# A low-rank gate product spread over four column groups of TensorE, and sample query rows spread by two row groups

**Trace summary.** One profiled execution on the slowest core, in us unless ns is written; L12 is line 12 of the kernel. 1 busy time (PEld: TensorE's weight loads), 2 busy tenths in 40 slices (PEclk: granted clock), 3 DMA queues, 4 the chain that ended last, 5 costly groups with the idle time before them and its releaser, 6 DMA issues.

```text
span 969.5 us, 16932 instructions; the slowest of 8 cores (962.2 to 969.5 us)
## 1 busy us (share of the span) xinstructions
PE 894.3 (92%) x5884; PEld 528.6 (55%) x5911; DVE 414.3 (43%) x949; ACT 454.7 (47%) x807; POOL 174.5 (18%) x227
## 2 busy tenths in 40 slices
PE   1687999998899899999889999999999999999996
PEld 0464887786676533333335556655566556555564
DVE  2344645745745477665675113221121222223345
ACT  2244544645564556656556332333335333335543
POOL 2169346247455100000010000000000000000000
PEclk9988999999999999999999999999999999999999
DMA  7993745302113866556569303140043100001112
GB/s 149 185 197 57 136 127 87 131 24 66 34 57 60 153 185 184 143 158 169 175 114 164 72 1 61 27 88 1 1 87 50 38 1 1 1 1 77 77 77 121
DMA packets 27922, 85.73 MB, mean 88 GB/s; under 512 B 4256, under 2 KB 12736, under 8 KB 22848
## 3 DMA queue, kind: packets, MB, share of 16 engines
q0 software_dynamic: 9312, 42.03, 25.8%
q1 hardware_dynamic: 18528, 42.63, 12.9%
HBM read 113.34 MB, written 13.34 MB: 131 GB/s over the span
## 4 chain that ended last, share of the span: by engine, by line
PE 82%; DMA 5%; DVE 4%; ACT 4%; issue 3%; POOL 2%; DVEq 0%; ACTq 0%; POOLq 0%; SPq 0%
PE ps L363 77%; DMA wg<-wi_g 3%; DMA xT<-xp 2%; PE ps L585 1%; POOL wout L1688 1%; ACT sq L869 1%; PE ps L705 1%; ACT rst L869 1%; POOL rst L1681 1%; DVE hT L1294 1%; PE ps L832 1%; ACT ez L869 1%; PE ps L725 0%; ACT L869 0%; DVE yH L1294 0%
## 5 line engine op out<-in xcount | busy, mean ns | idle before, releaser
L363 PE MATMUL ps<-hfT,wup 128*128 128x452 bf16 (+1 forms) x1280 | 227.4, 338 | 0.4 <-DVE hfT L1294 0.4
L363 PE MATMUL ps<-a,wdn 128*128 128x452 bf16 (+1 forms) x1280 | 227.6, 337 | 0.0
L1621 DVE TENSOR_TENSOR xT<-ps,xT 128x452 f32<-128x452 f32 (+1 forms) x160 | 94.0, 588 | 297.5 <-PE ps L363 297.5
L363 PEld LDWEIGHTS ps<-hfT,wup 128*128 128x128 bf16 x1280 | 124.9, 98 | 99.0 <-issue 0.9
L363 PEld LDWEIGHTS ps<-a,wdn 128*128 128x128 bf16 x1280 | 124.2, 97 | 100.3
L869 ACT ACTIVATE rr<-ps 128x452 f32<-128x452 f32 (+1 forms) x160 | 82.0, 512 | 204.2 <-PE ps L363 203.7
L869 ACT ACTIVATE a<-rr 128x452 bf16<-128x452 f32 (+1 forms) x160 | 87.5, 547 | 14.9 <-ACT rr L869 0.4
L363 PE MATMUL ps<-ex,B 128*128 128x512 bf16 x248 | 59.9, 381 | 1.6 <-issue 0.7
L363 PE MATMUL ps<-hm,A 128*128 128x512 bf16 x248 | 57.2, 380 | 1.7 <-DVE hm L1294 1.2
L1294 DVE SCALAR_TENSOR_TENSOR junk<-Kt,qb 128x256 bf16<-128x256 f32 x128 | 45.6, 421 | 8.7 <-ACT qb L1137 5.2
L869 ACT ACTIVATE sq<-xT 128x1024 bf16<-128x1024 f32 (+1 forms) x38 | 45.0, 1222 | 5.1 <-DMA xT<-xp 5.1
(11 more groups left out here) (216 smaller groups left out, 1130.7 us busy)
## 6 DMA issues: line engine op xcount, KB each, us to landing
Kt<-ck SPq DMA_DIRECT2D x16, 1024.0 KB, 5.5
xT<-xp SPq DMA_DIRECT2D x8, 1024.0 KB, 10.5
Vb<-cv POOLq DMA_DIRECT2D x16, 512.0 KB, 7.2
wup<-w_up POOLq DMA_DIRECT2D x8, 1024.0 KB, 11.7
wdn<-w_down POOLq DMA_DIRECT2D x8, 1024.0 KB, 15.6
y_p<-yH SPq DMA_DIRECT2D x8, 904.0 KB, 3.6
wout<-w_out POOLq DMA_DIRECT2D x1, 2048.0 KB, 18.9
xT<-w_km POOLq DMA_DIRECT2D x1, 2048.0 KB, 16.6
```

Of the source, the lines that this page charges most:

```text
L363: i = e.matmul(out, lhsT=lhs[k], rhs=rhs[k], start=k == 0, stop=k == len(lhs) - 1)
L1621: e.tensor_tensor(out=xv, in0=ps[:, 0:n_], in1=xv, op=ALU.add).then_inc(*S.inc("ps_out_dve", ("dn", p_, b, ct)))
```

**Starting point.**

| | us |
|---|---|
| median of 3 runs | 970.4 (969.51 to 972.21) |
| the profiled execution | 971.38 |
| its span on the slowest core, core 4 | 969.5 |
| spans of the 8 cores | 962.2 to 969.5 |
| PE busy | 894.3 |
| ACT busy | 454.7 |
| DVE busy | 414.3 |
| POOL busy | 174.5 |

**Reference program.**

```python
proj = einsum('btd,dc->btc', rmsnorm(x), w_in)      # ... f_low: the last 16 columns
u, q, k, v, gate, f_low = split(proj)
log_f = log_sigmoid(f_low @ w_forget_up + b_forget) / 16     # 16 -> 256 key channels
...                                                 # gated linear attention, w_out, residual
hm = rmsnorm(x); qm = hm @ w_qm                     # cross-attention, 1024 columns
s = qm . mem_k / 16 ; p = softmax(s) ; ctx = p . mem_v ; x += ctx @ w_om
...                                                 # squared-ReLU MLP, final norm
```

**Change tried.** The gate: wfl is padded to 32 columns (the added 16 are zero). In `low`, matmul k writes to the 32 output rows of column group k mod 4, so that each group holds the sum over two of the eight feature tiles. ACT reads all 128 rows and adds a bias column of `gains` that is 1 in row 16 and 0 elsewhere. wfu has the 16 rows of w_forget_up once in each group and b_forget in row 16, and z, which now contracts 128 rows, sums the four groups. The memsets of flT and flTs go. wfl, wfu, flT and flTs get the new sizes in SBUF, and wfl moves to a place of its own behind the samples' tiles; these lines are left out of the diff below.

The samples' query rows: `s_q` writes half 0 to rows 0 to 15 and half 1 to rows 32 to 47 of one bank, in turn for every k; ACT copies both after the last matmul; `s_bcast` takes both of its banks first and contracts rows 0 to 15 for half 0 and rows 32 to 47 for half 1. id48 holds the identity in both places already.

```diff
-    wi_fl = din("wi_fl", [128, 8, 16])
+    wi_fl = din("wi_fl", [128, 8, 32])
-    w_fu = din("w_fu", [32, 256])
+    w_fu = din("w_fu", [128, 256])
...
-    gains = din("gains", [128, 5, 8])
+    gains = din("gains", [128, 6, 8])
...
-                                   ("qs_bf", [16, 1024], BF16)], 177152)
+                                   ("qs_bf", [48, 512], BF16)], 177152)
...
-            q.wait_ge(*S.at("ps_full", ("qs", 1)))
+            q.wait_ge(*S.at("ps_full", "qs"))
...
                 p.wait_ge(*S.at("sq", b))
                 mms(ps[:, 0:BLK], [ones_bf[:]] * 8, [sq[:, c, :] for c in range(8)]).then_inc(*S.inc("ps_full", ("n", b)))
+            def low(ps, h, n_):
+
+
+                for k in range(8):
+                    P = slice(32 * (k % 4), 32 * (k % 4) + 32)
+                    i = e.matmul(ps[P, 0:n_], lhsT=wfl[:, k, :], rhs=h[:, k, 0:n_], start=k < 4, stop=k >= 4)
+                return i
+
             def fl(b):
                 ps = take(("fl", b))
                 p.wait_ge(*S.at("hT", b))
                 p.wait_ge(*S.at("w_fl", 0))
-                mms(ps[0:16, 0:BLK], [wfl[:, k, :] for k in range(8)], [hT[b % 2][:, k, :] for k in range(8)]).then_inc(*S.inc("ps_full", ("fl", b)))
+                low(ps, hT[b % 2], BLK).then_inc(*S.inc("ps_full", ("fl", b)))
             def z(b):
                 ps = take(("z", b))
...
-                mms(ps[0:16, 0:NS], [wfl[:, k, :] for k in range(8)], hs).then_inc(*S.inc("ps_full", "sfl"))
+                low(ps, hTs, NS).then_inc(*S.inc("ps_full", "sfl"))
...
             def s_q():
                 p.wait_ge(*S.at("hms", 0))
                 p.wait_ge(*S.at("w_qm", 0))
+                ps = take("qs")
+                for k in range(8):
+                    for half in range(2):
+                        i = e.matmul(ps[32 * half:32 * half + NS, :], lhsT=hms[:, k, :], rhs=wqm[:, k, half * 512:(half + 1) * 512], start=k == 0, stop=k == 7)
+                i.then_inc(*S.inc("ps_full", "qs"))
+
+            def s_bcast(s):
+                p.wait_ge(*S.at("ps_out_act", "qs"))
+                p.wait_ge(*S.at("w_id16", 0))
+                pss = [take(("qb", s, half)) for half in range(2)]
                 for half in range(2):
-                    ps = take(("qs", half))
-                    mms(ps[0:NS, :], [hms[:, k, :] for k in range(8)], [wqm[:, k, half * 512:(half + 1) * 512] for k in range(8)]).then_inc(
-                        *S.inc("ps_full", ("qs", half)))
-
-            def s_bcast(s):
-                p.wait_ge(*S.at("ps_out_act", ("qs", 1)))
-                p.wait_ge(*S.at("w_id16", 0))
-                for half in range(2):
-                    ps = take(("qb", s, half))
-                    e.matmul(ps[:, :], lhsT=id48[0:16, s:s + 1].broadcast_to([16, 128]), rhs=qs_bf[:, half * 512:(half + 1) * 512], start=True, stop=True).then_inc(
+                    P = slice(32 * half, 32 * half + NS)
+                    e.matmul(pss[half][:, :], lhsT=id48[P, s:s + 1].broadcast_to([16, 128]), rhs=qs_bf[P, :], start=True, stop=True).then_inc(
                         *S.inc("ps_full", ("qb", s, half)))
             def s_sums(s):
...
-                    a.wait_ge(*S.at("flT1", 0))
-                e.copy(out=flT[0:16, :], in_=ps[0:16, 0:BLK]).then_inc(*S.inc("ps_out_act", ("fl", b)))
+                    a.wait_ge(*S.at("gn", 0))
+                act(flT[:], ps[:, 0:BLK], AF.Identity, bias=gn[:, 5, 0:1]).then_inc(*S.inc("ps_out_act", ("fl", b)))
...
-                e.copy(out=flTs[0:16, :], in_=ps[0:16, 0:NS]).then_inc(*S.inc("ps_out_act", "sfl"))
+                act(flTs[:], ps[:, 0:NS], AF.Identity, bias=gn[:, 5, 0:1]).then_inc(*S.inc("ps_out_act", "sfl"))
...
                 if kt == 3:
                     ps = take("nms")
                     root("nms", ps[:, 0:NS], rstds2[:], 1024.0)
+            ps = take("qs")
             for half in range(2):
-                ps = take(("qs", half))
-                e.copy(out=qs_bf[:, half * 512:(half + 1) * 512], in_=ps[0:NS, :]).then_inc(*S.inc("ps_out_act", ("qs", half)))
+                P = slice(32 * half, 32 * half + NS)
+                i = e.copy(out=qs_bf[P, :], in_=ps[P, :])
+            i.then_inc(*S.inc("ps_out_act", "qs"))
             a.wait_ge(*S.at("gla_p", 0))
             a.wait_ge(*S.at("pool_s", 0))
             sqr2(("n2", 2), 2 * NB, (2, 3))
...
-            e.memset(flT[:], 1.0)
-            e.memset(flTs[:], 1.0).then_inc(*S.inc("flT1", 0))
...
-    wfu = np.zeros((32, 256), np.float32)
-    wfu[0:16] = np.asarray(w_forget_up)[0]
+    wfu = np.zeros((128, 256), np.float32)
+    for g in range(4):
+        wfu[32 * g:32 * g + 16] = np.asarray(w_forget_up)[0]
-                      (norm_mix_g[0], mem_norm_g[0], norm_mem_g[0], norm_ffn_g[0], norm_final_g)], axis=1)
+                      (norm_mix_g[0], mem_norm_g[0], norm_mem_g[0], norm_ffn_g[0], norm_final_g)]
+                     + [np.zeros((128, 8), np.float32)], axis=1)
+    gains[16, 5, 0] = 1.0
-        wi_g=f(wi[:, :, 1536:2048]), wi_fl=f(wi[:, :, 2048:2064]), w_fu=wfu,
+        wi_g=f(wi[:, :, 1536:2048]), wi_fl=f(np.concatenate([wi[:, :, 2048:2064], np.zeros((128, 8, 16), np.float32)], axis=2)), w_fu=wfu,
```

More of the change, by code:

```diff
@@ L186, in write_program @@
         gn, ones_bf, idb, mask, invc, glag, psc, id48, el, sel4 = row([
-            ("gn", [128, 5, 8], F32), ("ones_bf", [128, 128], BF16), ("idb", [128, 128], BF16), ("mask", [128, 128], F32),
+            ("gn", [128, 6, 8], F32), ("ones_bf", [128, 128], BF16), ("idb", [128, 128], BF16), ("mask", [128, 128], F32),
             ("invc", [128, 4, 16], F32), ("glag", [128, 4], F32), ("psc", [128, 4], F32), ("id48", [48, 16], BF16),
@@ L191, in write_program @@
         wout = at("wout", [128, 8, 1024], BF16, 68096)
-        wq, wk, wu_, wv, wg, wfl = row([
+        wq, wk, wu_, wv, wg = row([
             ("wq", [128, 8, 256], BF16), ("wk", [128, 8, 256], BF16), ("wu_", [128, 8, 512], BF16), ("wv", [128, 8, 512], BF16),
-            ("wg", [128, 8, 512], BF16), ("wfl", [128, 8, 16], BF16)], 84480)
+            ("wg", [128, 8, 512], BF16)], 84480)
         A = at("A", [128, 8, 1024], BF16, 117504)
@@ L206, in write_program @@
         uT, tA, tB, d0, wfu = row([("uT", [128, 4, 16 + BLK], F32), ("tA", [128, 16 + BLK], F32), ("tB", [128, 16 + BLK], F32),
-                                   ("d0", [128, BLK], F32), ("wfu", [32, 256], BF16)], 150528)
+                                   ("d0", [128, BLK], F32), ("wfu", [128, 256], BF16)], 150528)
         q00, q01, q10, q11, osq, mixO = row([("q00", [128, 2, BLK], BF16), ("q01", [128, 2, BLK], BF16), ("q10", [128, 2, BLK], BF16),
@@ L216, in write_program @@
             ("Sf", [128, 2, 128], F32), ("Sb0", [128, 2, 128], BF16), ("Sb1", [128, 2, 128], BF16),
-            ("flT", [32, BLK], BF16), ("rstd", [128, BLK], F32)], 177152)
+            ("flT", [128, BLK], BF16), ("rstd", [128, BLK], F32)], 177152)
         pooled, scT, Sb = [pl0, pl1], [sc0, sc1], [Sb0, Sb1]
@@ L229, in write_program @@
         hTs = at("hTs", [128, 8, 48], BF16, 207872)
-        (sqs, rstds, flTs, spS, dec, qs0, qs1, sgs, pooleds, oS, osqs, rsts, mixS, wsum, ks, vs) = row([
-            ("sqs", [128, 8, NS], BF16), ("rstds", [128, NS], F32), ("flTs", [32, NS], BF16), ("spS", [128, 2, NS], F32),
+        (sqs, rstds, flTs, spS, dec, qs0, qs1, sgs, pooleds, oS, osqs, rsts, mixS, wsum, ks, vs, wfl) = row([
+            ("sqs", [128, 8, NS], BF16), ("rstds", [128, NS], F32), ("flTs", [128, NS], BF16), ("spS", [128, 2, NS], F32),
             ("dec", [128, 2, NS], F32), ("qs0", [128, 2, NS], BF16), ("qs1", [128, 2, NS], BF16), ("sgs", [128, 4, NS], F32),
             ("pooleds", [128, 4, NS], BF16), ("oS", [128, 4, NS], F32), ("osqs", [128, 4, NS], BF16), ("rsts", [128, 4, NS], F32),
-            ("mixS", [128, 4, NS], BF16), ("wsum", [128, NS], F32), ("ks", [48, 2, 128], BF16), ("vs", [48, 2, 128], BF16)], 208896)
+            ("mixS", [128, 4, NS], BF16), ("wsum", [128, NS], F32), ("ks", [48, 2, 128], BF16), ("vs", [48, 2, 128], BF16), ("wfl", [128, 8, 32], BF16)], 208896)
         qTs = [qs0, qs1]
```

**Forecast.** TensorE (PE), busy 92% of the span, was taken as the bound. First stage 4.76 + s_q 1.46 + spreading 2.47 - loads 0.4 = 8.3 us faster, from 970.4 to 962.1 us; range 959.6 to 968.0.

**Outcome.** New time over old: 0.9911, so faster.

The kernel with the change takes 962.24 us (median of 4, 961.78 to 963.39); the kernel before, beside it on the same chip, 971.21 (4 runs). The ratio is 0.9911 [0.9893, 0.993], so 8.6 us faster. Repeated on another chip it was 962.7 us and 0.9916 [0.9903, 0.9928]. In some executions all cores of one die run at a lower granted clock and the time is longer; the ratios leave these out, the medians in us do not.

What follows compares the result with a forecast made beforehand.

Steps and rivals of the forecast that it cites:

- Four column groups in `fl`: The gate's eight low-rank products overlap at the pace of issue: 0.58 us saved per fl, bounds 0 and 0.65.
- `z` on 128 rows: Both array-shape turns around z go: 0.19 us where PE bounds both sides, 0.09 where ACT goes on; sz gains 0.15.
- Where that counts: Blocks 0, 1 and 5, where PE runs on after wo without a wait, give 2.31 us; blocks 2, 3 and 4 give 2.01.
- the absorbed rival: Overlap works, but DVE and ACT queues set the time in blocks 2 to 4 and ahead of block 0: 964.4 us, chance 0.14.
- Ahead of block 0: At fl(1), ACT's gate leaves only 0.37 of 0.58 us counting, less 0.08 for the flT copy: 0.29 saved.
- Loads: Larger wfl and wfu loads delay the start, with DMA engines 91% busy: 0.4 us lost, bounds 0 and 0.48.
- `s_q`: Query-row product's 16 matmuls run in pairs in two column groups: 1.46 us saved, where PE alone would give 1.7.
- the first spread can start at 347.05: After s_q, both copies end at 346.9 and the first spread can start at 347.05 instead of 348.51.
- Spreading: Each sample's two s_bcast matmuls overlap in two row groups: 0.19 us saved, counted 13 times, 2.47; bounds 0 and 3.04.
- nothing overlaps: Rival for fl, s_q and the spreading: no matmuls overlap at all, 0.4 us faster, 970.0 us, chance 0.11.
- column groups don't overlap: Rival: fl and s_q stream as now, only the spreading's row groups overlap; 2.9 us faster, 967.5 us, chance 0.10.
- a move to another group costs a turn: Rival in fl, s_q and the spreading: 77 moves at 0.10 us each make it slower, 977.7 us, chance 0.07.

Runs made afterwards that it cites:

- Runs 3: z and sz alone on 128 contracted rows, wfu zero from row 17 on, against the kernel before: 969.61 us, ratio 0.9975.
- 9: z and sz alone on 64 contracted rows, against the kernel before: 971.69 us, ratio 1.0026.
- 10: z and sz alone on 128 contracted rows, measured once more against the kernel before: 967.99 us, ratio 0.9978.
- the first with the contexts: The kernel after plus the samples' context matmuls in two column groups of one bank: 961.07 us, 0.9895 of the kernel before.
- the other order: The kernel after with fl neighbours sharing a column group and s_q half by half: 963.12 us, 0.992 of the kernel before.

**Why the prediction was right, and where its steps were not.**

The forecast was 962.1 us, the measurement 962.24. The direction and the mechanism held: matmuls of different groups overlap and the turns around `z` go. The sum held too, but in part by luck: single terms missed, and they offset each other. On cores at equal clock the stretches below give 0.85 + 0.85 + 0.95 + 1.3 in the blocks, nothing ahead of them, 1.13 at `s_q` and 2.56 in the spreading, 7.6 us in all. Of the rest to the measured 8.6, about 0.75 in the mean lies in wo7 to s_q, where more cores keep the clock, for which the forecast has no term.

**Four column groups in `fl`** overlap. The term of 0.58 was too small: I took the pace of issue, 25 ns, for the time between groups, and it is 3 to 4. The slot gains 0.65, the upper bound I had given. In wo1 to wo2 the gate gains 0.85 with z's 0.21, where 0.77 was forecast.

**`z` on 128 rows** loses both turns, 0.21 us in wo1 to wo2 against a term of 0.19. Runs 3, 9 and 10 show it.

**Where that counts** is the step that failed in part. wo0 to wo1 on cores at equal clock (34.14 to 33.29) and wo1 to wo2 gave 0.85, wo2 to wo3 0.95: blocks 0 to 2 gave all of it. In wo2 to wo3 the forecast is 0.82, with the 0.15 of `sz`. The trace has 0.73 for `fl` and `z` there, 0.09 for `sz`, and 0.14 for `s_low`, which was put at nothing: its slot fell from 0.29 to 0.15 us. But wo3 to wo6, blocks 3, 4 and 5, should have given 2.11. The six profiles that have four column groups in `fl` take 91.03, 91.56, 90.88, 91.53, 91.20 (the first with the contexts) and 91.28 (the other order); the seven without them take 92.06 to 92.78. The difference of the means is 1.1, about half the forecast. Two things take the rest, and the first is the absorbed rival. Core 1 has the same granted clock before and after in each of the three blocks (0.95, 1.00, 1.00). On it block 3 gives 0.75, block 4 gives 0.46 and block 5 gives 0.08, where 0.67, 0.67 and 0.77 were forecast. In block 4 PE waits longer for ACT's squares, first before, then after:

```profile
246.83 1.03 PE L363 MATMUL ps<-sq,ones_bf 128*128 128x256 bf16 x8 [1.19 <-ACT sq L869]
...
241.65 1.03 PE L363 MATMUL ps<-sq,ones_bf 128*128 128x256 bf16 x8 [1.58 <-ACT sq L879]
```

In block 5 short waits add up; the last is for mixO ahead of wo(6), where the kernel before had none:

```profile
286.91 0.60 PE L363 MATMUL ps<-pl,wout 128*128 128x256 bf16 x4 [0.16 <-DVE mixO L1380]
```

So the step "In blocks b = 0, 1 and 5 PE runs on after wo without a wait" failed for b = 5. The second thing is the clock, on some of the cores. The busy time by stretch shows it. The kernel before on core 4, block 3:

```profile
224.80:226.80 2.00, 0.44 (x12) 0.44 (x12) 1.74 (x7) 1.11 (x2) 1.24 (x2) 1.00 0.18 71
226.80:228.80 2.00, 1.21 (x11) 0.80 (x9) 0.00 (x0) 1.91 (x4) 0.02 (x1) 0.70 0.22 70
228.80:230.80 2.00, 2.00 (x12) 1.34 (x10) 0.00 (x0) 0.90 (x3) 2.00 (x1) 0.50 0.74 258
230.80:232.80 2.00, 2.00 (x19) 1.75 (x18) 1.57 (x4) 1.27 (x1) 1.71 (x4) 0.95 0.09 16
```

The kernel after on core 1:

```profile
220.20:222.20 2.00, 0.91 (x16) 0.66 (x16) 0.98 (x4) 1.87 (x4) 0.68 (x1) 0.94 0.35 131
222.20:224.20 2.00, 1.49 (x8) 1.06 (x9) 0.00 (x0) 1.91 (x5) 0.77 (x1) 0.50 0.29 75
224.20:226.20 2.00, 2.00 (x15) 1.55 (x14) 0.32 (x1) 0.31 (x3) 2.00 (x2) 0.71 0.51 196
```

And the kernel after on core 4, the slowest:

```profile
221.20:223.20 2.00, 0.91 (x16) 0.66 (x16) 1.00 (x4) 1.85 (x4) 0.70 (x1) 0.93 0.38 139
223.20:225.20 2.00, 1.48 (x8) 1.08 (x9) 0.00 (x0) 1.91 (x5) 0.76 (x1) 0.50 0.29 73
225.20:227.20 2.00, 2.00 (x11) 1.45 (x10) 0.30 (x1) 0.16 (x2) 2.00 (x2) 0.50 0.50 190
227.20:229.20 2.00, 2.00 (x11) 1.41 (x10) 2.00 (x6) 1.76 (x2) 1.55 (x4) 0.50 0.43 100
```

Here PE waits for the other engines (0.44 of 2 us busy, then 1.21), and afterwards runs at 1.2 GHz. Summed as (1 - clock) x 2 us, the rows of before miss 1.7 us of full clock, those of core 1 after also 1.7, those of core 4 after 3.1. Core 1 ends wo3 to wo6 in 90.70 and core 4 in 92.18, the kernel before in 91.99 to 93.48. So where the low stretch has its old length 1.3 us are gained, and where it is longer, on five of the eight cores in this execution, nothing is. The prediction had asked what is late next, but had no term for the clock after PE is idle.

**Ahead of block 0**, 0.29 was forecast. Up to z(1) cores at equal clock gained 0.34 (5.22 to 4.88), and the floor is set by ACT as forecast. But the kernel doesn't keep it. After z(1) ACT takes exp and ln (the rows `ez`), then DVE scans. Core 1 before, then after:

```profile
58.10 0.63 ACT L869 ACTIVATE ez<-ez 128x512 f32<-128x512 f32 x1
58.90 1.66 DVE L1314 TENSOR_TENSOR_SCAN cum<-d,ez 128x256 f32<-128x256 f32 x2 [9.79 <-ACT ez L869]
...
56.39 0.63 ACT L879 ACTIVATE ez<-ez 128x512 f32<-128x512 f32 x1
57.59 1.67 DVE L1326 TENSOR_TENSOR_SCAN cum<-d,ez 128x256 f32<-128x256 f32 x2 [10.29 <-ACT ez L879]
```

From the end of `ez` to the scan it is 0.17 us before and 0.57 after. It is 0.17 on every core of the seven profiles without the four column groups and 0.56 to 0.59 on every core of the six with them; in the later blocks it is 0.17 before and after. ACT's next squares, on which PE waits, come behind this scan: from g(0) to their sum it is 13.46 us on core 1 before and 13.53 after. So the term gave nothing. Why the scan starts later there is open.

**Loads**: 0.4 lost was forecast, and no run resolves it.

**`s_q`**: forecast 1.46, gained 1.13. The streams and both copies came as forecast: copies from 2.00 to 3.16 us after the start (forecast 1.98 to 3.1). The step that failed is "the first spread can start at 347.05", 0.15 after the copies. It starts 0.36 after them. The earlier trace rows had it: the second copy ended at 348.11 and the spread began at 348.51, 0.40 later.

**Spreading**: 0.19 a sample was forecast, 0.21 measured (3 ns between groups, not 25), on each of the 12 steps from b0 to b12. Of the last three steps nothing is left at "up": b12 to up is 31.32 before, 31.46 and 31.14 after, and the kernel with the query rows alone takes 30.44 or 31.4 to 31.7 on a core, as the kernel before does. Together 2.56 against 2.47. The three waits of PE on Ebf all lie behind b12 (in the kernel after at 468.5, 484.0 and 489.6), and in all they grew from 3.1 to 3.6 us: PE comes to them earlier and ACT does not. So it was right not to count 3 of the 16.

The first stage from g(0) to s_q gained 3.7 and 5.1 us in the two profiles of the change, 4.4 in the mean, against 4.76 forecast: in that mean, 0.75 at the end of the stage, where more cores keep the clock, makes up for part of what blocks 3 to 5 and the stretch ahead of block 0 kept. The forecast has no such term: this part of the agreement is luck.

Of the rivals, "nothing overlaps", "column groups don't overlap" and "a move to another group costs a turn" fall on the starts alone: 3 to 4 ns from group to group. "Absorbed" was right for block 5, for part of block 4 and ahead of block 0.

**What to carry to other kernels.**

Small-output or small-contraction matmuls that stand in a row are worth putting side by side: four column groups made eight products of 256 columns cost 0.33 us instead of 0.98, and two groups took `s_q` from 3.62 to 1.90. The products around them count too: let the neighbour use the full array, even with zero weights, and its two turns of 0.1 us go. Read the step from an ACT result to PE's next start off the trace (0.36 to 0.40 us here) before a gain of PE is written down as a gain of the kernel, and follow each gain to the next wait: 0.34 us at z(1) was gone at the next squares. And where PE idles for a few microseconds, expect the lower clock after it on some cores and not on others: judge a change of one per cent by stretches that agree among all cores.

**What the runs showed of the hardware that was not expected.**

- Matmuls of different column or row groups start 3 to 4 ns apart in the woven order and 6 to 9 in the unwoven one; within a group the second starts 0.12 us after the first for 256 columns (0.11 for one group alone), and the pace stays 0.216 us for 512.
- A matmul of a free group passes waiting ones of another group: in `s_q` half by half the second train began at 872 ns instead of behind 1514, and a context matmul started at 357.18 us, ahead of a sum at 357.20 that stands before it in the program.
- After the same 2.75 idle microseconds in the same execution, the granted clock went to 1.2 GHz on one core and stayed at 2.4 on another, worth 1.65 us.
- A copy on ACT with a bias pointer from 128 partitions took 0.47 us where the plain one from 16 took 0.36, 0.11 more; 0.08 was forecast.
